# Skipping the empty slots of a token gather, and another order of the routing tables

**Profile.** How to read it: one execution, slowest core, us unless ns; L and a number is a source line. 1 busy time by engine, 2 the same in 40 slices (tenths; PEclk the granted TensorE clock), 3 DMA queues, 4 the chain that set the end, 5 groups by cost and what they waited for, 6 DMA issues and landing times.

```text
span 824.0 us, 13773 instructions
## 1 busy us (share of the span) xinstructions
PE 755.0 (92%) x5071; PEld 365.6 (44%) x5071; DVE 390.0 (47%) x868; ACT 133.9 (16%) x284; POOL 38.5 (5%) x48
## 2 busy tenths in 40 slices
PE   4989999879999889999999999999999999999993
PEld 0545434565545534344354345344433443453441
DVE  2135395483674435445354335444542453354336
ACT  2122110210112111111111111111120111111110
POOL 0000001000000100000000000000000000000000
PEclk9999999989999989999999999999999999999997
DMA  9995445515612879999999999999999999999991
GB/s 346 385 359 192 169 154 204 205 37 162 235 51 103 338 325 400 421 421 420 421 421 420 422 420 420 423 420 420 421 420 420 423 420 420 421 420 422 420 400 80
DMA packets 50057, 276.03 MB, mean 335 GB/s; under 512 B 5293, under 2 KB 7725, under 8 KB 22769
## 3 DMA queue, kind: packets, MB, share of 16 engines
q1 hardware_dynamic: 45424, 258.92, 77.7%
q0 software_dynamic: 4608, 16.78, 5.1%
HBM read 270.58 MB, written 5.10 MB: 335 GB/s over the span
## 4 chain that ended last, share of the span: by engine, by line
PE 45%; DMA 40%; DVE 7%; SPq 3%; issue 2%; ACT 1%; POOL 0%; DVEq 0%; POOLq 0%; ACTq 0%
PE ps L519 43%; DMA raw_gu<-in_w_exp_up 34%; DMA xg<-h_spill,slot_row 3%; DMA ada<-in_w_ada 1%; DMA ada2a<-in_w_ada 1%; SPq L455 1%; SPq L378 1%; PE ps L956 1%; SPq L456 1%; SPq L392 1%; PE ps L600 1%; DVE h L1583 0%; DVE h L1584 0%; DVE x1b L1829 0%; DVE acc L1828 0%
## 5 line engine op out<-in xcount | busy, mean ns | idle before, releaser
L519 PE MATMUL ps<-raw_gu,xs 128*32 128x512 f32 x2048 | 227.9, 597 | 25.0 <-DMA raw_gu<-in_w_exp_up 21.0
L519 PEld LDWEIGHTS ps<-raw_gu,xs 128*32 128x32 f32 x2048 | 69.8, 110 | 181.2 <-issue 165.4
L1787 DVE TENSOR_TENSOR acc<-acc,ps 128x512 f32<-128x512 f32 x198 | 121.0, 680 | 0.9 <-PE ps L519 0.9
L519 PE MATMUL ps<-raw_dn,ast 128*32 128x512 f32 x1024 | 116.5, 595 | 0.0
L1772 DVE SCALAR_TENSOR_TENSOR act_a<-ps,small,sil 128x256 f32<-128x256 f32 x32 | 15.5, 484 | 207.7 <-ACT sil L1215 207.7
L519 PE MATMUL ps<-ys,place 128*128 128x512 f32 x396 | 107.9, 409 | 1.5 <-DVE ys L1780 1.5
L519 PEld LDWEIGHTS ps<-ys,place 128*128 128x128 f32 x396 | 69.7, 189 | 41.0 <-issue 29.2
L1780 DVE TENSOR_TENSOR ys<-ps,ys 128x512 fp32r<-128x512 f32 x64 | 44.3, 692 | 70.0 <-ACT ys L1228 57.1
L1862 POOL DMA_INDIRECT xg<-h_spill,slot_row x32 | 30.3, 946 | 580.0 <-DVE slot_row L1712 575.1
L1228 ACT CAST ys<-ps 128x512 fp32r<-128x512 f32 x64 | 37.5, 586 | 121.5 <-PE ps L519 121.5
L519 PEld LDWEIGHTS ps<-raw_dn,ast 128*32 128x32 f32 x1024 | 30.0, 109 | 60.2 <-issue 58.1
(11 more groups left out here) (283 smaller groups left out, 612.1 us busy)
## 6 DMA issues: line engine op xcount, KB each, us to landing
raw_gu<-in_w_exp_gate SPq DMA_DIRECT2D x64, 1024.0 KB
raw_gu<-in_w_exp_up SPq DMA_DIRECT2D x64, 1024.0 KB
raw_dn<-in_w_exp_down SPq DMA_DIRECT2D x64, 1024.0 KB, 19.8
ada<-in_w_ada SPq DMA_DIRECT2D x16, 512.0 KB, 11.3
ada2a<-in_w_ada SPq DMA_DIRECT2D x8, 1024.0 KB, 4.5
ada2b<-in_w_ada SPq DMA_DIRECT2D x8, 1024.0 KB, 4.8
w_out<-in_w_out SPq DMA_DIRECT2D x1, 4096.0 KB, 13.4
w_qk<-in_w_in SPq DMA_DIRECT2D x2, 1024.0 KB, 14.4
```

The lines of the kernel that those rows point to most:

```text
L519: return nc.tensor.matmul(out, l, r, start=first, stop=last)
L1787: V.tensor_tensor(a, a, ps[:, 4 + (6 * half + k) % 4, :], ALU.add).then_inc(S["acc_done"], 1)
```

**Timings so far.**

| | before |
|---|---|
| time, median of 3 runs | 826.14 us |
| the profiled execution: its time, its span | 825.84 us, 824.0 us |
| PE, DVE, ACT, POOL busy | 92%, 47%, 16%, 5% |
| DMA moved | 276.03 MB, mean 335 GB/s |
| hardware queue q1 | 45424 packets, 258.92 MB, 77.7% of 16 engines |
| software queue q0 (the gathers) | 4608 packets, 16.78 MB, 5.1% |
| chain that ended last | PE 45%, DMA 40%, DVE 7%, SyncE's queue 3% |

**Task.**

```python
N_EXPERTS = 64; TOP_K = 8; D_EXPERT = 256
scores = sigmoid(t @ w_router)                    # t: (384, 1024)
sel = scores + b_router                           # four of eight groups are kept, then the top 8 experts
w = take_along_axis(scores, top_e); w = w / sum(w) * 2.5
gates = sum(one_hot(top_e, 64) * w[..., None], axis=-2)
a = silu(einsum('td,edf->tef', t, w_exp_gate)) * einsum('td,edf->tef', t, w_exp_up)
routed = einsum('tef,efd->td', a * gates[:, :, None], w_exp_down)
shared = (silu(t @ w_sh_gate) * (t @ w_sh_up)) @ w_sh_down
y = x + gt2 * (routed + shared)
```

**Patch.** Token numbers in the tables are counted down: 384 minus the token's index, so that an empty slot (a zero) becomes row 384, which does not exist. The gather gets a bound of 383 and leaves out rows beyond it. The buffer `xg` is set to zero once, before the first gather. In front of the loop the experts' row is made before the two transposed tables, the shared expert's third block is split 2 + 6 instead of 4 + 4, the three small transposes of the shared expert come together, and the first product of slots (`gate_slots(0)`) comes after one block of `shared_down` instead of two; the lists that give the PSUM banks their turns follow.

```diff
@@ -74,9 +74,9 @@
     qoff = np.broadcast_to(QTR * np.concatenate([within, (np.arange(QOVER) % 2)[None]], 1), (P, QMAIN + QOVER))
     step = np.broadcast_to(SLOT * np.arange(TOK // SLOT), (P, TOK // SLOT))
     four = np.broadcast_to(4 * np.arange(NOVER // 4), (P, NOVER // 4))
-    token = np.broadcast_to((np.arange(TOK) + 1).astype(np.float32), (P, TOK))
+    token = np.broadcast_to((TOK - np.arange(TOK)).astype(np.float32), (P, TOK))
     mine = (i[:, None] // QTR == (np.arange(2 * QPU) % QPU)[None, :]).astype(np.float32)
-    number = i[:, None] + 1 + P * np.arange(NT)[None, :]
+    number = TOK - i[:, None] - P * np.arange(NT)[None, :]
     return np.ascontiguousarray(np.concatenate(
         [ident, before, after, strict, c, s, slot, earlier, np.ones((P, P)), token, mine, number,
          over, percol, minus, rankof, qoff, step, four], 1).astype(np.float32))
@@ -344,7 +344,7 @@
                 + ["A00", "A01", "kendT0", "kendT1", "U0", "U1", "p0T", "o0"] + [f"p1T{h}" for h in range(MH)]
                 + ["A10", "A11", "pv0", "pv1", "o1", "mT00", "mT01"] + [f"p2T{h}" for h in range(MH)]
                 + ["A20", "A21", "pv2", "mT10", "mT11", "o2", "mT20", "mT21"]
-                + ["pos", "key", "tabP", "tabG", "tabR", "tabJ", "tabK", "start", "overR", "overJ", "overK"])
+                + ["pos", "key", "tabR", "tabP", "tabG", "tabJ", "tabK", "start", "overR", "overJ", "overK"])
         misc_no = {n: k for k, n in enumerate(misc)}
 
         proj = ([f"mla{t}" for t in range(NT)] + [f"qk{k}" for k in range(4)] + [f"v{t}" for t in range(NT)]
@@ -353,7 +353,7 @@
         wo = [f"wo{t}{n}" for t in range(NT) for n in range(2)] + [f"sg{t}" for t in range(NT)]
         wo_no = {n: k for k, n in enumerate(wo)}
         hr = [f"{n}{t}{x}" for t in range(NT) for n, x in (("h", 0), ("h", 1), ("r", ""))] \
-            + [f"{n}{t}{x}" for t in range(NT) for n, x in (("sa", ""), ("sd", 0), ("sd", 1))]
+            + [f"sa{t}" for t in range(NT)] + [f"sd{t}{n}" for t in range(NT) for n in range(2)]
         hr_no = {n: k for k, n in enumerate(hr)}
         NADA = 16
 
@@ -904,19 +904,19 @@
             for t in range(NT):
                 mm(o[0:NE, NE:NE + 2], maskb[:, t, :], countb, t == 0, False)
             mm(o[0:NE, NE:NE + 2], lc("minus")[0:1], ident[0:1, 0:2], False, True).then_inc(S["misc_done"], 1)
-            shared_up(2, range(NC // 2))
+            shared_up(2, range(2))
+            pe.wait_ge(S["ownm_ready"], 1)
+            o = open_misc("tabR")
+            mm(o[0:1, 0:NE].rearrange("p (u j) -> p u j", j=2), lc("percol")[0:NE],
+               ownm[0:NE].rearrange("e (u q) -> e u q", q=QPU)[:, :, 0::QPU - 1], True, True).then_inc(S["misc_done"], 1)
             pe.wait_ge(S["misc_sb"], misc_no["pos"] + 1)
             for n, z in (("tabP", posp), ("tabG", weight)):
                 o = open_misc(n)
                 for t in range(NT):
                     last = nc.tensor.transpose(o[0:NE, t * P:(t + 1) * P], z[:, t, :], ident)
                 last.then_inc(S["misc_done"], 1)
-            pe.wait_ge(S["ownm_ready"], 1)
-            o = open_misc("tabR")
-            mm(o[0:1, 0:NE].rearrange("p (u j) -> p u j", j=2), lc("percol")[0:NE],
-               ownm[0:NE].rearrange("e (u q) -> e u q", q=QPU)[:, :, 0::QPU - 1], True, True).then_inc(S["misc_done"], 1)
             shared_turn(0)
-            shared_up(2, range(NC // 2, NC))
+            shared_up(2, range(2, NC))
             pe.wait_ge(S["misc_sb"], misc_no["tabG"] + 1)
             for n, z in (("tabJ", poT), ("tabK", gaT)):
                 o = open_misc(n)
@@ -926,12 +926,12 @@
             pe.wait_ge(S["cnt_sb"], 1)
             o = open_misc("start")
             mm(o[0:NE, 0:1], strict[0:NE, 0:NE], ntile[0:NE], True, True).then_inc(S["misc_done"], 1)
+            shared_turn(1)
+            shared_turn(2)
             shared_down(0)
-            shared_turn(1)
-            shared_down(1)
             pe.wait_ge(S["pick_ready"], 1)
             gate_slots(0)
-            shared_turn(2)
+            shared_down(1)
             pe.wait_ge(S["owner_ready"], 1)
             o = open_misc("overR")
             mm(o[0:1, 0:NOVER], lc("percol")[0:NE], owner[0:NE], True, True)
@@ -1202,10 +1202,10 @@
             shared_silu(1)
             shared_turned(0)
             shared_silu(2)
+            shared_turned(1)
+            shared_turned(2)
             shared_out(0)
-            shared_turned(1)
             shared_out(1)
-            shared_turned(2)
             shared_out(2)
 
             def silu(p, half):
@@ -1667,14 +1667,14 @@
             dve.wait_ge(S["misc_sb"], misc_no["key"] + 1)
             own(V.tensor_reduce(rank[0:NE], kcmp[0:NE], AX.X, ALU.add))
             V.tensor_scalar(ownm[0:NE], lc("rankof")[0:NE], rank[0:NE], None, ALU.is_equal).then_inc(S["ownm_ready"], 1)
+            i = take("tabR")
+            freed(V.tensor_copy(jobs[0:1, 0:NE], i[0:1, 0:NE]))
+            dve.wait_ge(S["misc_sb"], misc_no["tabR"] + 1)
+            dve.sem_inc(S["jobs_ready"], 1)
             i = take("tabP")
             freed(V.tensor_copy(poT[0:NE].rearrange("p t j -> p (t j)"), i[0:NE, 0:TOK]))
             i = take("tabG")
             freed(V.tensor_copy(gaT[0:NE].rearrange("p t j -> p (t j)"), i[0:NE, 0:TOK]))
-            i = take("tabR")
-            freed(V.tensor_copy(jobs[0:1, 0:NE], i[0:1, 0:NE]))
-            dve.wait_ge(S["misc_sb"], misc_no["tabR"] + 1)
-            dve.sem_inc(S["jobs_ready"], 1)
             V.tensor_scalar(wide[0:NE], rank[0:NE], float(WIDE), float(QTR), ALU.is_lt, ALU.mult)
             own(V.tensor_scalar(narrow[0:NE], rank[0:NE], float(NE - WIDE), float(QTR), ALU.is_ge, ALU.mult))
             own(V.scalar_tensor_tensor(cap[0:NE], wide[0:NE], float(SLOT), narrow[0:NE], ALU.add, ALU.subtract))
@@ -1709,7 +1709,7 @@
 
                 dve.wait_ge(S["gates_done"], p + 1)
                 o = ps[:, 3, PAIR:PAIR + 2 * GCOL].rearrange("p (k g) -> p k g", k=2)
-                V.tensor_scalar(slot_row[:].unsqueeze(2), o[:, :, 2 * QPU:2 * QPU + 1], 1.0, 0.0, ALU.subtract, ALU.max).then_inc(S["row_ready"], 1)
+                V.tensor_scalar(slot_row[:].unsqueeze(2), o[:, :, 2 * QPU:2 * QPU + 1], -1.0, float(TOK), ALU.mult, ALU.add).then_inc(S["row_ready"], 1)
                 V.tensor_copy(next_slots[:, 0:2].unsqueeze(2), o[:, :, 2 * QPU:2 * QPU + 1])
                 V.tensor_tensor(gtmp, o[:, :, 0:2 * QPU], mine.unsqueeze(1).to_broadcast([P, 2, 2 * QPU]), ALU.mult).then_inc(S["gtmp_ready"], 1)
                 dve.wait_ge(S["gtmp_ready"], p + 1)
@@ -1859,10 +1859,13 @@
                 pool.wait_ge(S["row_ready"], p + 1)
                 pool.sem_inc(S["row_taken"], 1)
                 for half in range(2):
-                    G.indirect_dma_start(xg[:, half], None, h2_dram, bass.IndirectOffsetOnAxis(ap=slot_row[:, half:half + 1], axis=0))\
+                    G.indirect_dma_start(xg[:, half], None, h2_dram, bass.IndirectOffsetOnAxis(ap=slot_row[:, half:half + 1], axis=0),
+                                         bounds_check=TOK - 1, oob_is_err=False)\
                         .then_inc(xg_in[half], 16)
 
             pool.wait_ge(S["h2_out"], 16 * NT)
+            G.memset(xg[:], 0.0).then_inc(S["pool_chain"], 1)
+            pool.wait_ge(S["pool_chain"], NT + 5)
             gather(0)
             pool.wait_ge(S["tables_ready"], 1)
             final = pool.value_load(jobs[0:1, NJOB + 1:NJOB + 2], min_val=NMAIN // 2 - 1, max_val=NUNIT // 2 - 1)
```

**Forecast.** The prediction took DMA transfers to set the pair loop's pace. 10 us in the loop and 3 in front would give 813; a part taken off for uneven dealing made it 815 us, 8 times in 10 between 810 and 821.

**Effect.** The edit hardly moved the run time (-0.43%).

The kernel takes 821.65 us (median of 5 runs, 821.0 to 822.14) against 825.56 us of the kernel before in the same comparison: a ratio of 0.9957, 95% interval 0.9937 to 0.9976, so faster by 3.9 us. The prediction was 815 us, in a range of 810 to 821.

What follows compares the result with a forecast made beforehand.

Steps and rivals of the forecast that it cites:

- The loop is paced by the DMA queues, and the gathers are part of that stream.: In the pair loop, queues move 400 to 423 GB/s without a break; gathers are 16.78 MB, 42 us of the sixteen engines.
- A skipped row costs nothing.: In the gathers, assumed for the gain; the rival, a skipped row costing as much as a fetched one, ends near 829 us.
- 1024 rows leave the stream, 10 us; if they are dealt unevenly, the busiest engine still saves perhaps 5.: In the loop's gathers, 4.19 MB less at 421 GB/s saves 10.0 us; the busiest DMA engine perhaps only 5 us.
- Empty slots lie at the ends of quarters.: In the gathers, where 3072 of 4096 slots are filled; the reason given for possibly uneven dealing and taking off a part.
- TensorE's 21.0 us of waiting for weights can take the gain in.: In the costliest group of matmuls, 21.0 of 25.0 us idle is for expert weights, enough to absorb the 10.0 us.
- In front, 3 us.: Before the loop, one shared block less before the picks' product lets the first gather's rows be asked for about 3 us earlier.
- The microsecond off the first fetch: At the first pair's gather, the fetch of 11.90 us was to lose perhaps a microsecond.
- Loads that start earlier buy little by themselves.: In front, first weights some 3 us earlier buy little alone, because the weight buffers fill before the first pair has run.

**Why the prediction was wrong.**

The main cause of the outcome: the skipped rows took 10 us off the DMA engines' mean time, but nearly nothing off the engine that finishes last, and the expert loop runs at that engine's pace. With 1024 rows, as many as the change skips, left out at every fourth slot position, so evenly over the engines, the kernel took 810.61 us; with the same number left out in one block of positions, 96 to 127, it took 821.37, and the whole change, timed in another comparison, took 821.65. What the kernel gained, it gained for the most part in front of the loop, where the new order of the tables took 4.1 us off; with that order alone, and every row fetched, it took 822.3 us against 824.33 of the kernel before in the same comparison.

- *The loop is paced by the DMA queues, and the gathers are part of that stream.* Right. Leaving out a quarter of the rows evenly took the period of a pair from 32.4 to 31.8 us; 64 rows of 4 KB at 421 GB/s are 0.62 us.
- *A skipped row costs nothing.* Right in effect: it stays a packet, of 4 bytes and 9.7 ns, against 162 ns for a row.
- *1024 rows leave the stream, 10 us; if they are dealt unevenly, the busiest engine still saves perhaps 5.* This is the step that failed. The unevenness was named and then given half of the gain, without asking which positions are always full, and the forecast took only 2 us off for it. In the whole change the last landings of a pair's down-projection weights pull away from the first, from 5.2 us in pair 1 to 14.4 in pair 15, and the last of them keeps the old period of 32.4 us: from pair 1 to pair 15 the busiest engine saved nothing that can be told (453.5 us, against 454.0 in the kernel before and 453.5 with the new order alone). From the first expert matmuls to the last weights the skipping brought 1.4 us on top of the new order, and 2.3 on the old order of the tables, where leaving out every fourth slot brought 9.3.
- *Empty slots lie at the ends of quarters.* True of quarters that are full in part only, but it matters more which quarter. Counted from the reference's routing with its inputs, the four quarters of the 32 units hold 1024, 858, 702 and 488 tokens of 1024 places each: the first quarter is always full, and half of all empty slots lie in the last. For one transfer to 128 partitions the Trainium skill, page DMA: Bandwidth & Descriptors, section The descriptor swizzle, gives partitions 0 to 63 (here the slot positions) to engines 0 to 7 and 64 to 127 to engines 8 to 15, four neighbours at a time; by it, as an estimate, engines 0 to 3 have no empty slot at all in this routing (256 rows of 256) and engine 15 fetches 84. The runs agree as far as they reach: with positions 96 to 127 left out, the first landings came 1.2 us a pair earlier than the last (pairs 2 to 7: every 31.2 against 32.4 us), about what 8 rows of 162 ns take, half of an engine's 16 rows of a pair. No trace here names the engine of a packet, so whether it is the engine or something else that goes with the slot position stays open.
- *TensorE's 21.0 us of waiting for weights can take the gain in.* Never put to the test by the change: they are 21.0 us again. With every fourth slot left out the waits in the loop fell from 19.8 to 15.2 us, and the time went down with them.
- *In front, 3 us.* Right in kind, short by a quarter. From the routing mask to the first expert matmuls it is 34.6 us instead of 38.7, 4.1 us, and the new order alone has all of it but for 0.1 us (34.7). The product of the picks starts 4.1 us sooner, not 3. The microsecond off the first fetch was not there: 11.78 us against 11.90.
- *Loads that start earlier buy little by themselves.* In line with the traces, but not tried alone.

The timed gain, 3.9 us with an interval of 2.0 to 5.2 (0.9976 and 0.9937 of 825.56), is less than the 6.2 us that the two profiled executions show from the mask on (4.1 in front of the expert matmuls, 2.1 behind). The mask itself stood 2.0 us later in the profiled execution after. The zeroing of `xg`, which the prediction gave no time, is 0.35 us of that: it runs from 256.40 to 258.20 us, and the VectorE instruction of the routing that starts beside it takes 0.55 us instead of 0.20. In the three other kernels with the zeroing this instruction takes 0.51 or 0.52 us, in the other one without it 0.20. The remaining 1.7 us stand ahead of anything that the change does on an engine; their cause is open.

Also open is why the skipping brought 1.4 to 2.3 us at all. From the first expert matmuls to pair 1's last increment it is 30.7 us in the kernel before and 30.4 with the new order alone, but 28.9 with the skipping alone and 29.1 with both. The chain of waits of the two without skipping holds the second gather there (12.46 and 12.47 us), that of the two with it does not; that this is the reason is not shown.

**What to carry to other kernels.**

A DMA transfer is over when its last engine is done, so work taken out of a DMA-bound stream counts only as far as the busiest engine loses it: ask at which positions the work drops out, and which engines serve those positions, before the bytes are divided by the rate. A DMA share near 1 and a saved mean are no evidence of a gain; the spread between the first and the last of a transfer's increments shows whether the engines are evenly loaded. If sparse rows are to be skipped, place the gaps so that every engine gets its share of them.

**What the runs showed of the hardware.**

- A row outside the bound of an indirect transfer still makes a packet, of 4 bytes: the gathers' queue has 512 such packets before (16 for each of its 32 transfers) and 1536 after, 9.7 ns each. GpSimd's issue took 990 ns with the bound, 939 without.
- The DMA engines do not wait for each other from transfer to transfer: the fast ones ran 12.5 to 15.2 us ahead of the last one within the weights' two sets of buffers, and stopped gaining there. That the buffers set this limit is argued, since a transfer is only asked for once a buffer is free; no run changed their number. The Trainium skill, page DMA: Bandwidth & Descriptors, section Why a DMA increments its semaphore by 16 and not by 1, says that the semaphore counts the engines of a DMA, which finish independently, and that only the full count means that all data has landed; the traces agree, with landings of one pair of transfers up to 15.2 us apart.
- GpSimd's zeroing of a 128x2048 buffer (1.80 us) held up a small VectorE instruction beside it: 0.51 to 0.55 us in the four kernels with the zeroing, 0.20 in the two without, and in all four it ended 0.05 to 0.06 us after the zeroing did.
